# Sample queries' latents by groups of four heads, the first norm's weights apart, and the memory rows behind the first head blocks

## The chip, the cores and the metric

The kernel runs on one core of a Trainium2 chip, in one launch. The metric is device time in microseconds (us), the median of several runs. A profile is one more execution, of which the hardware records every instruction of the engines: PE (TensorE, matrix products; PEld are its weight loads), ACT (ScalarE), DVE (VectorE), POOL (GpSimd) and SP (SyncE, which only starts transfers here).

## What is computed

One inference step of two layers over 256 new prompt rows and 8 sample rows, both of width 2048. Each layer has a mixer (a gated convolution branch and an 8-head latent attention, joined by `w_out`) and a cross-attention into 256 memory rows. All in float32. The lines that matter here:

```python
def rms_norm(x, g):                       # over the 2048 columns of a row
    return x * lax.rsqrt(jnp.mean(x * x, axis=-1, keepdims=True) + EPS) * g

def mixer_sublayer(x, pos, conv_ctx, lp, past):
    hn = rms_norm(x, lp["norm_mix_pre"])
    a, b_glu, g_conv, q_lat, kv_lat, k_pe, g_mla = split_in_proj(hn, lp["w_in"])
    ...
    q = jnp.einsum("bsr,rhe->bshe", rms_norm(q_lat, lp["q_norm_g"]), lp["w_uq"])
    q_nope, q_pe = q[..., :QK_NOPE], rope(q[..., QK_NOPE:], pos)
    ...

def mla_sample_attention(q_nope, q_pe, c_new, kpe_new, c_past, kpe_past, w_uk, w_uv):
    q_lat = jnp.einsum("bqhe,rhe->bqhr", q_nope, w_uk)   # 8 sample rows, 8 heads, 128 -> 256
    s_past = (jnp.einsum("bqhr,bkr->bhqk", q_lat, c_past)
              + jnp.einsum("bqhe,bke->bhqk", q_pe, kpe_past))
    ...

def memory_kv(mem, lp):                   # mem: the 256 memory rows, the same in both layers
    mn = rms_norm(mem, lp["norm_mem"])
    return jnp.einsum("bmd,dhe->bmhe", mn, lp["w_mk"]), jnp.einsum("bmd,dhe->bmhe", mn, lp["w_mv"])
```

## The kernel before

**Units.** The 264 rows (256 prompt, 8 sample) are held with the model dimension on the partitions. Every large weight matrix is read in blocks of 2048 x 128, 1 MB each. A block is one unit: 16 slices of the model dimension, and for each three matmuls, `Ahi` with `whi`, `Alo` with `whi`, `Ahi` with `wlo` (L665 to L667), since each float32 operand is split into two parts of less precision. SP loads a block into one of two places of `stage`; ACT copies its upper part to `whi` (L1297, the line of every ACT copy); DVE subtracts and writes `wlo` (L1891; L1896 for the key's half blocks); then PE works. SP's next load into the same place waits for both parts (`split_hi`, `split_lo`); ACT's next copy waits for PE's end of the unit two before.

**Order of a layer.** Six units for the latents (keys and values, then queries), two half blocks for the shared rotary key, and then the head units, 32 of them, four for each of the 8 heads: the first 2, then for each head four in turn, with the attention pieces between them: `up_products(h)` behind the first, `head_scores(h)` behind the second, `head_turns(h)` (transposes of the softmax, which wait for `p_rdy`) behind the third, `head_values(h)` behind the fourth. Memory keys, output, memory values and cross-attention follow. The loop over layers runs twice. Every engine has its program written out in this order, with semaphores between them.

**Latent queries.** In `head_scores` (L816), two matmuls take the transposed up-projection `wukTS` (128 x 256, copied by ACT from the transposes of `wuk`) as stationary and the 8 sample columns of `qnS` as moving operand, and DVE copies the result to `QLt` (`head_latent`, L2080), with 16 columns for each head. The cached attention reads `QLt` after all heads (L884).

**Start.** PE transposes x as it lands: `xN` comes in four transfers of 512 columns (`x_load`), the 8 sample rows in `xsN`. All ten norm vectors and biases come in ten small transfers of ACT's queue into `prow`, and PE transposes them together (L619) after the tenth; ACT copies them to `parall`. With them ACT and DVE make the operand `Ahi`, `Alo`, without the row factor, which is applied later: the row factor comes from the sums of squares of `xN` (`junk`, L1328), on ACT.

**Queues.** SP issues x, then two weight blocks, then the other latent blocks with one of four pieces of the memory rows `memN` (512 KB) after each. POOL issues the small constants (`dmask`, page table, `cosT`, `sinT`, `cmask`, `cwN` for the convolution's taps), the convolution's state `ctxN` behind the first unit, and `load_up(0, 0)`, the up-projection weights of the first pair of heads, behind the fourth.

Of the kernel before, what the change touches and what calls it, by code (L numbers as in the profile page):

```python
# [89 lines left out]
def build(nc, A, O):  # L90
# [89 lines left out]
    wukTS = at("wukTS", [P, 256], W + 36960)  # L180
# [63 lines left out]
    def C(name, n, first=1, natural=False):  # L244
# [14 lines left out]
    row_load, taps_load = S("row_load"), S("taps_load")  # L259
# [20 lines left out]
    sc_mm, ql_mm, ql_ev, ex_rdy, p_rdy = (C(n, H) for n in ("sc_mm", "ql_mm", "ql_ev", "ex_rdy", "p_rdy"))  # L280
# [26 lines left out]
    qm_rdy, ym_rdy, yex, yr_rdy, ypT_mm, ypT_ev, yo_mm, yo_ev, yoT_mm = (  # L307
        C(n, 1) for n in ("qm_rdy", "ym_rdy", "yex", "yr_rdy", "ypT_mm", "ypT_ev", "yo_mm", "yo_ev", "yoT_mm"))
# [87 lines left out]
    def _(sp):  # L396
# [3 lines left out]
        for q in range(4):  # L400
            w = slice(512 * q, 512 * q + 512)
            sp.dma_start(xN[:, :, w], x_d[:, :, w]).then_inc(x_load[q], 16)
            if q == 0:
                sp.dma_start(xsN[:, :], A["x_sample"].rearrange("b s d -> (b s) d")).then_inc(mem_load, 16)

        for j in range(NST):
# [16 lines left out]
        for l in range(L):  # L423
            for j in range(6):
# [61 lines left out]
    def _(pool):  # L486
# [7 lines left out]
        for t, n in ((cosT, "c_cos"), (sinT, "c_sin"), (cmask, "c_mask")):  # L494
            pool.dma_start(t[:, :], A[n]).then_inc(const_load, 16)
        for l in range(L):
            pool.dma_start(cwN[l][:, :], A["conv_w"][l]).then_inc(taps_load, 16)
        pool.wait_ge(const_load, 16 * 12)

        for l in range(L):  # L500

            wait_apart(pool, unit_done.sem, unit_done.at(l, 1 + l))
# [19 lines left out]
            wait_apart(pool, unit_done.sem, unit_done.at(l, 4))  # L522
# [73 lines left out]
    def _(pe):  # L596
# [20 lines left out]
        pe.wait_ge(row_load, 16 * 10)  # L617
        for l in range(L):
            last = tr(HE[:, l * NPAR:(l + 1) * NPAR], prow[:, l, :], ident[0:NPAR, 0:NPAR])  # L619
        last.then_inc(pro_mm, 1)  # L620
# [5 lines left out]
        pe.wait_ge(pro_dve, 1)  # L626
        x_columns(1, 2, U[0])
        pe.wait_ge(x_load[3], 16)
        pe.wait_ge(pro_act, 1)
        x_columns(0, 3, U[1])  # L630
        pe.wait_ge(pro_dve, 3)
        x_columns(1, 3, HB)

# [6 lines left out]

        pe.wait_ge(pro_act, 3)
        pe.wait_ge(pro_dve, 7)
# [10 lines left out]
        for l in range(L):  # L653
# [112 lines left out]
            def up_products(h):  # L766
# [9 lines left out]
                pe.wait_ge(ql_ev.sem, ql_ev.at(l, h))  # L776
# [22 lines left out]
            def head_scores(h):  # L799
# [37 lines left out]
            for h in range(H - 1):  # L837
# [6 lines left out]
                head_turns(h)  # L844
                unit(u + 3, 3, Ah, Al)
# [123 lines left out]
            unit(U_MK - 1, 1, Ah, Al)  # L969
            head_turns(H - 1)  # L970
            wait_apart(pe, ql_ev.sem, ql_ev.at(l, H))
# [5 lines left out]
            pe.wait_ge(mem_scl, l + 1)  # L977
            memory_columns(0)
# [248 lines left out]
            tr(HC[:, 256:256 + R], doX[:, :], ident[0:R, 0:R]).then_inc(yoT_mm.sem, 1)  # L1227
# [1353 lines left out]
```

## Time and profile before

| | us |
|---|---|
| three runs, median | 1234.44 |
| three runs, lowest and highest | 1232.59, 1239.28 |
| the profiled execution, its own time | 1237.49 |
| its span in the trace | 1235.8 |
| PE busy in the span | 1176.3 |
| ACT busy | 634.2 |
| DVE busy | 881.4 |

The profiled execution had a mean granted TensorE clock of 0.987 of full speed. The span is 1.7 us shorter than its execution's own time, since the trace begins and ends with instructions. A row of the timeline is a stretch of one instruction, or of several alike in a row (x4): its start, its length, the engine, the source line and operation, what it writes and reads, and in brackets how long the engine had stood idle and what released it. Starts are in us from the span's start.

### The profile page before, as it was taken

Reading aid. Unit: us, or ns where it says so; the run is one execution under the profiler, and the core shown is the slowest. Engines: PE = TensorE matmul, PEld = TensorE weight load, DVE = VectorE, ACT = ScalarE, POOL = GpSimd, SP = SyncE. Lnnn points to the kernel's source line nnn. Section 1 sums busy time; section 2 is a strip of 40 time slices with the busy share of each in tenths; the row PEclk is TensorE's granted clock in tenths of the full one; section 3 lists DMA queues with packets and bytes.
Section 4 is the critical chain, followed back from the end, with each engine's and each line's share of the span. In section 5 each row is a group of like instructions: output and inputs, shape, how many; then the busy total and the mean of one; then the engine's idle time right before and its main releaser. Section 6 shows DMA issues by size and latency. Waiting matters only on the chain. (4 is left out here: it accounts for less than half of the span.)

```text
span 1235.8 us, 25117 instructions
## 1 busy us (share of the span) xinstructions
PE 1176.3 (95%) x9862; PEld 1077.8 (87%) x9862; DVE 881.4 (71%) x1521; ACT 634.2 (51%) x1089; POOL 165.5 (13%) x280
## 2 busy tenths in 40 slices
PE   4999999999999999998969999999999999999988
PEld 4998999999777899996859999999986779999867
DVE  5679888888867544666386998888887673448645
ACT  5584444444457444555654644444435664447444
POOL 2200101010344000131002010101013520002200
PEclk8998999999999999999989999999999999999999
DMA  7964646464657466695338657464655765668742
GB/s 217 247 180 126 184 122 185 123 182 129 196 163 220 148 185 186 196 298 197 96 89 216 183 154 217 126 182 124 187 142 145 218 199 154 186 173 244 251 151 71
DMA packets 319257, 216.08 MB, mean 175 GB/s; under 512 B 21653, under 2 KB 300545, under 8 KB 318843
## 3 DMA queue, kind: packets, MB, share of 16 engines
q1 hardware_dynamic: 302304, 166.74, 48.7%
q0 software_dynamic: 16512, 47.73, 12.2%
q8 instruction: 72, 1.18, 0.4%
q14 instruction: 39, 0.31, 0.1%
q10 hardware_dynamic: 330, 0.11, 0.0%
HBM read 209.31 MB, written 7.15 MB: 175 GB/s over the span
## 5 line engine op out<-in xcount | busy, mean ns | idle before, releaser
L1297 ACT ACTIVATE whi<-stage 128x2048 fp32r<-128x2048 f32 (+2 forms) x157 | 272.8, 1739 | 305.6 <-PE U L667 254.8
L1891 DVE TENSOR_TENSOR wlo<-stage,whi 128x2048 fp32r<-128x2048 f32 x138 | 315.8, 2289 | 156.2 <-ACT whi L1297 156.0
L665 PE MATMUL U<-Ahi,whi 128*128 128x264 f32 x1152 | 334.4, 290 | 7.7 <-issue 7.6
L666 PE MATMUL U<-Alo,whi 128*128 128x264 f32 x1152 | 328.6, 285 | 0.0
L667 PE MATMUL U<-Ahi,wlo 128*128 128x264 f32 x1152 | 327.9, 285 | 0.0
L665 PEld LDWEIGHTS U<-Ahi,whi 128*128 128x128 f32 x1152 | 219.3, 190 | 8.5 <-issue 7.8
L666 PEld LDWEIGHTS U<-Alo,whi 128*128 128x128 f32 x1152 | 219.5, 191 | 0.0
L667 PEld LDWEIGHTS U<-Ahi,wlo 128*128 128x128 f32 x1152 | 218.2, 189 | 0.0
L2058 DVE SCALAR_TENSOR_TENSOR acc<-uext,cwall,acc 128x256 f32<-128x256 f32 x464 | 188.5, 477 | 0.1
L665 PE MATMUL U<-Bhi,whi 128*128 128x264 f32 x384 | 109.0, 284 | 0.0
L666 PE MATMUL U<-Blo,whi 128*128 128x264 f32 x384 | 108.8, 283 | 0.0
L667 PE MATMUL U<-Bhi,wlo 128*128 128x264 f32 x384 | 108.7, 283 | 0.0
L681 PE MATMUL U<-Ahi,whi 128*128 128x256 f32 (+1 forms) x320 | 96.3, 301 | 11.5 <-DVE Alo L2416 10.6
L682 PE MATMUL U<-Alo,whi 128*128 128x256 f32 (+1 forms) x320 | 90.8, 284 | 0.0
L683 PE MATMUL U<-Ahi,wlo 128*128 128x256 f32 (+1 forms) x320 | 90.7, 283 | 0.0
L681 PEld LDWEIGHTS U<-Ahi,whi 128*128 128x128 f32 x320 | 61.1, 191 | 17.0 <-issue 10.7
L666 PEld LDWEIGHTS U<-Blo,whi 128*128 128x128 f32 x384 | 72.4, 188 | 0.0
L665 PEld LDWEIGHTS U<-Bhi,whi 128*128 128x128 f32 x384 | 72.3, 188 | 0.0
L667 PEld LDWEIGHTS U<-Bhi,wlo 128*128 128x128 f32 x384 | 72.0, 187 | 0.0
L681 PE MATMUL U<-Bhi,whi 128*128 128x264 f32 x224 | 67.7, 302 | 4.3 <-DVE wlo L1891 3.1
L682 PE MATMUL U<-Blo,whi 128*128 128x264 f32 x224 | 64.2, 286 | 0.0
L683 PE MATMUL U<-Bhi,wlo 128*128 128x264 f32 x224 | 64.0, 286 | 0.0
(432 smaller groups left out, 2171.9 us busy)
## 6 DMA issues: line engine op xcount, KB each, us to landing
stage<-in_w_in SPq DMA_DIRECT2D x76, 1024.0 KB, 5.9
stage<-in_w_out SPq DMA_DIRECT2D x32, 1024.0 KB, 6.2
stage<-in_w_mk SPq DMA_DIRECT2D x8, 1024.0 KB, 6.1
cp<-in_cache_kv_latent POOLq DMA_DIRECT2D x64, 128.0 KB, 3.1
cp<-in_cache_kv_latent SPq DMA_DIRECT2D x64, 128.0 KB, 2.9
stage<-in_w_mv SPq DMA_DIRECT2D x8, 1024.0 KB, 5.7
Kt<-in_cache_mem_k POOLq DMA_DIRECT2D x16, 512.0 KB, 5.3
stage<-in_w_xq SPq DMA_DIRECT2D x8, 1024.0 KB, 7.3
```

Source lines behind the costliest of these rows:

```text
L665: mm(bk[:, 0:cols], whi[:, s, w], hi[:, k, :], start=(k == 0), stop=False)
L666: mm(bk[:, 0:cols], whi[:, s, w], lo[:, k, :], start=False, stop=False)
L667: last = mm(bk[:, 0:cols], wlo[:, s, w], hi[:, k, :], start=False, stop=(k == KC - 1))
L681: mm(o, whi[:, s, w], hi[:, k, :], start=(k == 0), stop=False)
L682: mm(o, whi[:, s, w], lo[:, k, :], start=False, stop=False)
L683: last = mm(o, wlo[:, s, w], hi[:, k, :], start=False, stop=(k == KC - 1))
L1297: return A_(out, in_, ACT.Copy, scale=scale)
L1891: ins = V.tensor_tensor(wlo[:, s, :], stage[:, s, :], whi[:, s, :].bitcast(F32), ALU.subtract)
L2058: ins = V.scalar_tensor_tensor(a, uext[:, k:k + TP], w, a, ALU.mult, ALU.add)
```

## The change

Three parts.

*Latent queries.* Each head's transposed `wuk` goes to a tile of its own, `wukT[h % 4]`, and its 8 sample columns to `qn8`. Behind the scores of heads 3 and 7, PE forms four heads' products with `qn8` as stationary and `wukT` as moving operand, into four groups of partitions of one bank. DVE copies them to `qlS`; PE transposes it in two pieces (`latent_turns`); DVE writes `QLt` for the four heads at once (`latent_columns`). `up_products` waits for ACT's copy, no longer for DVE's. At the end of the heads the first memory columns go ahead of the transposes of `kvT`.

*Start.* The vector `norm_mix_pre` gets a semaphore of its own. PE transposes its 16 rows first, and the other rows behind x; ACT copies them in two later pieces. The first weight block is asked for behind half of x; ACT and DVE split it ahead of the operand's last pieces. Some banks and some evacuations change places.

*Queues.* The four `memN` transfers stand behind the loads of the first two head units. The constants `cosT`, `sinT`, `cmask` and the taps move behind the fifth unit on POOL, `load_up(0, 0)` waits for them, and the state `ctxN` waits for a unit more in layer 0.

```diff
@@ SP
+        load_x(0)
+        sp.dma_start(xsN[:, :], A["x_sample"].rearrange("b s d -> (b s) d")).then_inc(mem_load, 16)
+        load_x(1)
+        load_first(0)
+        load_x(2)
+        load_x(3)
+        load_first(1)
...
-                if l == 0 and j >= 2:
-                    t, w = j % 2, slice((j // 4) * (D // 2), (j // 4 + 1) * (D // 2))
-                    sp.dma_start(memN[t][:, w], mem_d[:, t, w]).then_inc(mem_load, 16)
-            if l == 0:
-                sp.wait_ge(const_load, 16 * 12)
...
+                if l == 0 and j == 1:
+                    for t in range(2):
+                        for w in (slice(0, D // 2), slice(D // 2, D)):
+                            sp.dma_start(memN[t][:, w], mem_d[:, t, w]).then_inc(mem_load, 16)
+                    sp.wait_ge(const_load, 16 * 12)
@@ POOL
-            wait_apart(pool, unit_done.sem, unit_done.at(l, 1 + l))
+            wait_apart(pool, unit_done.sem, unit_done.at(l, 2))
...
-            wait_apart(pool, unit_done.sem, unit_done.at(l, 4))
+            wait_apart(pool, unit_done.sem, unit_done.at(l, 4 if l else 5))
+            if l == 0:
+                for e in range(L):
+                    pool.dma_start(cwN[e][:, :], A["conv_w"][e]).then_inc(taps_load, 16)
+                for t, n in ((cosT, "c_cos"), (sinT, "c_sin"), (cmask, "c_mask")):
+                    pool.dma_start(t[:, :], A[n]).then_inc(const_load, 16)
+                pool.wait_ge(const_load, 16 * 12)
             load_up(0, 0)
@@ PE
-        pe.wait_ge(row_load, 16 * 10)
-        for l in range(L):
-            last = tr(HE[:, l * NPAR:(l + 1) * NPAR], prow[:, l, :], ident[0:NPAR, 0:NPAR])
-        last.then_inc(pro_mm, 1)
+        pe.wait_ge(mix_load, 16)
+        tr(HE[:, 0:KC], prow[0:KC, 0, :], ident[0:KC, 0:KC]).then_inc(pro_mm, 1)
...
-                pe.wait_ge(ql_ev.sem, ql_ev.at(l, h))
+                pe.wait_ge(wkT_ev.sem, wkT_ev.at(l, h))
+                if h == 4:
+                    pe.wait_ge(ql_ev.sem, ql_ev.at(l, 2))
...
-                pe.wait_ge(wkT_ev.sem, wkT_ev.at(l, h + 1))
+                if h % 4 == 3:
+                    pe.wait_ge(wkT_ev.sem, wkT_ev.at(l, h + 1))
+                    for g in range(4):
+                        last = mm(HD[32 * g:32 * g + NB, 256:512], qn8[:, g, :], wukT[g][:, :], start=True, stop=True)
+                    last.then_inc(ql_mm.sem, 1)
+
+            def latent_turns(q):
+
+                pe.wait_ge(ql_ev.sem, ql_ev.at(l, 2 * q + 1))
                 for c in range(2):
-                    last = mm(HD[:, 256 + NB * c:256 + NB * (c + 1)], wukTS[:, c * P:(c + 1) * P], qnS[:, TP:T],
-                              start=True, stop=True)
+                    last = tr(HD[:, 256 + c * P:256 + c * P + R], qlS[:, c * P:(c + 1) * P], ident[0:R, 0:R])
                 last.then_inc(ql_mm.sem, 1)
@@ ACT
-                copy(parall[:, :, :].rearrange("p l n -> p (l n)"), HE[:, 0:L * NPAR]).then_inc(pro_act, 1)
+                copy(parall[:, 0, 0:KC], HE[:, 0:KC]).then_inc(pro_act, 1)
                 for q in range(4):
...
                     raw_upper(0, q, Ahi, G_MIX, par)
+                    if q < 3:
+                        x_evac((6, 8, 10)[q], q + 1, (HC, ST, HB)[q])
                     if q == 0:
-                        x_evac(6, 1, HC)
-                    if q == 2:
                         hi(0, 0)
                 hi(1, 1)
+                act.wait_ge(pro_mm, 11)
+                copy(parall[:, 0, KC:NPAR], HE[:, 2 * KC:KC + NPAR])
+                copy(parall[:, 1, :], HE[:, KC + NPAR:KC + 2 * NPAR]).then_inc(pro_act, 1)
...
+                copy(qn8[:, h % 4, :], HA[:, TP:T])
                 copy(qnS[:, :], HA[:, 0:T]).then_inc(qn_ev.sem, 1)
@@ DVE
-            def head_latent(h):
+            def head_latent(q):
 
-                dve.wait_ge(ql_mm.sem, ql_mm.at(l, h + 1))
-                V.tensor_copy(QLt[:, :, :, h], HD[:, 256:272].rearrange("p (c b) -> p c b", b=NB)).then_inc(ql_ev.sem, 1)
+                dve.wait_ge(ql_mm.sem, ql_mm.at(l, 2 * q + 1))
+                V.tensor_copy(qlS[:, :], HD[0:R, 256:512]).then_inc(ql_ev.sem, 1)
+
+            def latent_columns(q):
+
+                dve.wait_ge(ql_mm.sem, ql_mm.at(l, 2 * q + 2))
+                V.tensor_copy(QLt[:, :, :, 4 * q:4 * q + 4].rearrange("p c b g -> p c g b"),
+                              HD[:, 256:512].rearrange("p (c g x) -> p c g x", c=2, x=32)[:, :, :, 0:NB]
+                              ).then_inc(ql_ev.sem, 1)
```

SP's queue at the start of the program, before. `stage` is a weight block; 128x8x64 is a half block of the rotary key; memN_55 and memN_56 are the two halves of the memory rows:

```order
L402 DMA xN<-in_x_prompt 128x2x512 x3
L407 DMA stage<-in_w_in 128x16x128 x2
L417 DMA stage<-in_w_in 128x16x128 [waits split_lo,split_hi]
L430 DMA memN_55<-in_mem_prompt 128x1024
L417 DMA stage<-in_w_in 128x16x128 [waits split_lo,split_hi]
L430 DMA memN_56<-in_mem_prompt 128x1024
L417 DMA stage<-in_w_in 128x16x128 [waits split_lo,split_hi]
L430 DMA memN_55<-in_mem_prompt 128x1024
L417 DMA stage<-in_w_in 128x16x128 [waits split_lo,split_hi]
L430 DMA memN_56<-in_mem_prompt 128x1024
L417 DMA stage<-in_w_in 128x8x64 [waits split_lo,split_hi,const_load]
L417 DMA stage<-in_w_in 128x8x64 [waits split_lo,split_hi]
```

And in the changed kernel:

```order
L407 DMA xN<-in_x_prompt 128x2x512
L411 DMA stage<-in_w_in 128x16x128
L407 DMA xN<-in_x_prompt 128x2x512 x2
L411 DMA stage<-in_w_in 128x16x128
L429 DMA stage<-in_w_in 128x16x128 [waits split_lo,split_hi] x4
L429 DMA stage<-in_w_in 128x8x64 [waits split_lo,split_hi] x2
L429 DMA stage<-in_w_in 128x16x128 [waits split_lo,split_hi] x2
L448 DMA memN_55<-in_mem_prompt 128x1024 x2
L448 DMA memN_56<-in_mem_prompt 128x1024 x2
L429 DMA stage<-in_w_in 128x16x128 [waits split_lo,split_hi,const_load]
L429 DMA stage<-in_w_in 128x16x128 [waits split_lo,split_hi] x29
```

The first block stands one half of x sooner, and all memory rows stand together between the second head unit's block and the third's, which also takes over the wait for the constants.

PE behind the scores of head 3 in layer 0, before; `sS` are the softmax rows, and U is a unit's bank:

```order
L810 MATMUL HE<-kvS,qnS 128x256
L811 MATMUL HE<-kpeT,qpr 128x256
L816 MATMUL HD<-qnS,wukTS 128x8 [waits wkT_ev]
L816 MATMUL HD<-qnS,wukTS 128x8
L665 MATMUL U<-Ahi,whi 128x264 [waits u_evac,split_lo]
L666 MATMUL U<-Alo,whi 128x264
```

The same place in the changed kernel, where the numbers behind `wukT` are the four tiles and `qn_95` is `qn8`:

```order
L831 MATMUL HD<-wukT_90,qn_95 8x256 [waits wkT_ev]
L831 MATMUL HD<-wukT_91,qn_95 8x256
L831 MATMUL HD<-wukT_92,qn_95 8x256
L831 MATMUL HD<-wukT_93,qn_95 8x256
L677 MATMUL U<-Ahi,whi 128x264 [waits u_evac,split_lo]
L678 MATMUL U<-Alo,whi 128x264
```

The two transposes of the group, behind that head's softmax turns:

```order
L845 MATMUL HE<-ident,sS 128x128 [waits p_rdy]
L845 MATMUL HE<-ident,sS 128x128 x2
L838 MATMUL HD<-ident,qlS 128x104 [waits ql_ev]
L838 MATMUL HD<-ident,qlS 128x104
L677 MATMUL U<-Ahi,whi 128x264 [waits u_evac,split_lo]
```

Two matmuls of 8 columns behind every head's scores became four of 256 columns behind every fourth head's, and two transposes came one unit later.

## Rows read from the trace of the kernel before

**Rows 1.** The page's busy times, share of the span, instructions.
```profile
PE 1176.3 (95%) x9862; PEld 1077.8 (87%) x9862; DVE 881.4 (71%) x1521; ACT 634.2 (51%) x1089; POOL 165.5 (13%) x280
```

**Rows 2.** PE's waits: us in total, times, longest.
```profile
PE HE L824 <- ACT sS L1297: 2.1, 3, 1.0
```

**Rows 3.** Timeline of the start; SPq is SP's issue of transfers.
```profile
3.75 9.14 SPq L407 DMA_DIRECT2D stage<-in_w_in  x2
...
6.16 1.94 PE L607 MATMUL U<-ident,xN 128*128 128x128 f32 x8 [6.16 <-DMA xN<-in_x_prompt]
...
8.03 1.87 PE L615 MATMUL HAB<-ident,xsN 8*128 8x8 f32 x16
...
12.81 0.35 ACT L1297 ACTIVATE parall<-HE 128x220 f32<-128x220 f32 x1 [2.73 <-PE HE L619]
...
22.27 2.28 DVE L1891 TENSOR_TENSOR wlo<-stage,whi 128x2048 fp32r<-128x2048 f32 x1
...
24.77 0.56 PE L665 MATMUL U<-Ahi,whi 128*128 128x264 f32 x1 [7.60 <-issue]
...
26.92 1.91 ACT L1328 ACTIVATE junk<-xN 128x2048 bf16<-128x2048 f32 x1
...
33.26 1.92 ACT L1297 ACTIVATE whi<-stage 128x2048 fp32r<-128x2048 f32 x1 [4.34 <-PE U L667]
```

**Rows 4.** Windows: us, PE busy, PEld, DVE, ACT, POOL, PEclk, DMA share, GB/s.
```profile
26.00:36.00 10.00, 10.00 (x69) 10.00 (x69) 3.25 (x4) 5.55 (x8) 2.28 (x5) 0.80 1.09 315
...
29.00:30.00 1.00, 1.00 (x7) 1.00 (x6) 0.00 (x0) 0.00 (x0) 0.00 (x0) 0.53 1.23 338
...
53.00:62.00 9.00, 9.00 (x76) 8.85 (x75) 8.93 (x15) 3.67 (x7) 5.14 (x7) 1.00 0.64 182
...
105.00:112.00 7.00, 7.00 (x30) 6.35 (x30) 6.90 (x15) 0.99 (x4) 0.00 (x0) 0.51 0.35 97
```

**Rows 5.** Transfers issued from 3.7, then from 24: count, KB, us to landing.
```profile
stage<-in_w_in SPq DMA_DIRECT2D x1, 1024.0 KB, 15.1
...
stage<-in_w_in SPq DMA_DIRECT2D x1, 1024.0 KB, 6.1
```

**Rows 6.** Timeline from the rotary key to head 0's softmax, layer 0.
```profile
65.40 0.69 DVE L1896 TENSOR_TENSOR whi<-stage,whi 128x512 fp32r<-128x512 f32 x1 [3.06 <-ACT whi L1297]
...
79.08 1.92 ACT L1297 ACTIVATE whi<-stage 128x2048 fp32r<-128x2048 f32 x1 [2.24 <-PE U L667]
...
79.18 0.43 DVE L1989 TENSOR_TENSOR qpr<-qpr,cosT 128x264 f32<-128x264 f32 x1
...
89.75 2.29 DVE L1891 TENSOR_TENSOR wlo<-stage,whi 128x2048 fp32r<-128x2048 f32 x1 [2.51 <-ACT whi L1297]
...
103.54 0.46 PE L810 MATMUL HE<-kvS,qnS 128*128 128x128 f32 x2 [1.65 <-DVE qpr L1992]
...
112.94 0.80 ACT L1297 ACTIVATE sS<-sS,sm 128x128 f32<-128x128 f32 x2 [1.92 <-DVE sm L2085]
...
115.06 0.49 PE L824 MATMUL HE<-ident,sS 128*128 128x128 f32 x3
```

**Rows 7.** PE behind the scores of head 0 and head 1, layer 0.
```profile
106.10 1.02 PE L816 MATMUL HD<-qnS,wukTS 128*128 128x8 f32 x4
...
106.98 0.57 PE L665 MATMUL U<-Ahi,whi 128*128 128x264 f32 x1
...
139.17 0.61 PE L816 MATMUL HD<-qnS,wukTS 128*128 128x8 f32 x4
...
139.64 0.37 PE L665 MATMUL U<-Ahi,whi 128*128 128x264 f32 x1
```

**Rows 8.** PE's timeline: transposes of `wuk`, and the cached attention.
```profile
158.10 0.38 PE L778 MATMUL HD<-ident,wuk 128*128 128x128 f32 x2
...
158.32 1.50 PE L783 MATMUL HAB<-qT,wuqR 128*128 128x264 f32 x6
...
339.31 1.05 PE L884 MATMUL HC<-KT,QLt 128*8 128x256 f32 x16 [0.56 <-ACT KTr L1297]
```

More of the change, by code:

```diff
@@ L179, in build @@
     pTS = at("pTS", [P, 384], W + 35424)
-    wukTS = at("wukTS", [P, 256], W + 36960)
+    wukT = [at(f"wukT{g}", [P, 256], o) for g, o in enumerate((W + 36960, W + 24256, B1 + 15 * T * 4, B0 + 15 * T * 4))]
+    qlS = at("qlS", [96 + NB, KVL], W + 36960)
+    qn8 = at("qn8", [P, 4, NB], W + 28544)
     kpO = at("kpO", [P, 2, DR], W + 29184)
@@ L279, in build @@
     qn_mm, qn_ev, kv_mm, kv_ev = C("qn_mm", H), C("qn_ev", H), C("kv_mm", H), C("kv_ev", H)
-    sc_mm, ql_mm, ql_ev, ex_rdy, p_rdy = (C(n, H) for n in ("sc_mm", "ql_mm", "ql_ev", "ex_rdy", "p_rdy"))
+    sc_mm, ex_rdy, p_rdy = (C(n, H) for n in ("sc_mm", "ex_rdy", "p_rdy"))
+    ql_mm, ql_ev = C("ql_mm", 4), C("ql_ev", 4)
     m_rdy = C("m_rdy", 2 * H)
@@ L306, in build @@
     kT_mm, kT_act, kT_dve, ys_mm = (C(n, NB) for n in ("kT_mm", "kT_act", "kT_dve", "ys_mm"))
-    qm_rdy, ym_rdy, yex, yr_rdy, ypT_mm, ypT_ev, yo_mm, yo_ev, yoT_mm = (
-        C(n, 1) for n in ("qm_rdy", "ym_rdy", "yex", "yr_rdy", "ypT_mm", "ypT_ev", "yo_mm", "yo_ev", "yoT_mm"))
+    qm_rdy, ym_rdy, yex, yr_rdy, ypT_mm, ypT_ev, yo_ev = (
+        C(n, 1) for n in ("qm_rdy", "ym_rdy", "yex", "yr_rdy", "ypT_mm", "ypT_ev", "yo_ev"))
+    yo_mm = C("yo_mm", 2)
     xo_hi, xo_lo = C("xo_hi", MH + 1), C("xo_lo", 1)
@@ L399, in _, with load_x, load_first @@
         mem_d = A["mem_prompt"].rearrange("a (t p) d -> p (a t) d", p=P)
-        for q in range(4):
+        def load_x(q):
             w = slice(512 * q, 512 * q + 512)
             sp.dma_start(xN[:, :, w], x_d[:, :, w]).then_inc(x_load[q], 16)
-            if q == 0:
-                sp.dma_start(xsN[:, :], A["x_sample"].rearrange("b s d -> (b s) d")).then_inc(mem_load, 16)
-        for j in range(NST):
+        def load_first(j):
             sp.dma_start(stage[:, j, :].rearrange("p (k n) -> p k n", n=P), w_in[:, 0:KC, COL_KV + P * j:COL_KV + P * (j + 1)]
                          ).then_inc(stage_full[j], 16)
+        load_x(0)
[5 more added lines that the diff above has]
+        load_first(1)
         for c in credited:
@@ L493, in _ @@
         pool.dma_start(ptab[:, :], A["page_table"].rearrange("(a b) g -> a (b g)", a=1)).then_inc(const_load, 16)
-        for t, n in ((cosT, "c_cos"), (sinT, "c_sin"), (cmask, "c_mask")):
-            pool.dma_start(t[:, :], A[n]).then_inc(const_load, 16)
         for l in range(L):
-            pool.dma_start(cwN[l][:, :], A["conv_w"][l]).then_inc(taps_load, 16)
-        pool.wait_ge(const_load, 16 * 12)
-        for l in range(L):
-            wait_apart(pool, unit_done.sem, unit_done.at(l, 1 + l))
+            wait_apart(pool, unit_done.sem, unit_done.at(l, 2))
             for b in range(NB):
@@ L625, in _ @@
         x_columns(0, 2, HD)
-        pe.wait_ge(pro_dve, 1)
-        x_columns(1, 2, U[0])
+        x_columns(1, 2, ST)
         pe.wait_ge(x_load[3], 16)
-        pe.wait_ge(pro_act, 1)
-        x_columns(0, 3, U[1])
+        pe.wait_ge(pro_dve, 2)
+        x_columns(0, 3, HA)
         pe.wait_ge(pro_dve, 3)
         x_columns(1, 3, HB)
+        pe.wait_ge(row_load, 16 * 9)
+        pe.wait_ge(pro_act, 2)
+        for l in range(L):
+            o = KC + l * NPAR
+            last = tr(HE[:, o:o + NPAR], prow[:, l, :], ident[0:NPAR, 0:NPAR])
+        last.then_inc(pro_mm, 1)
         def row_factors():
@@ L844, in _ @@
                 head_turns(h)
+                if h == 3:
+                    latent_turns(0)
                 unit(u + 3, 3, Ah, Al)
@@ L969, in _ @@
             unit(U_MK - 1, 1, Ah, Al)
+            latent_turns(1)
             head_turns(H - 1)
-            wait_apart(pe, ql_ev.sem, ql_ev.at(l, H))
+            pe.wait_ge(mem_scl, l + 1)
+            memory_columns(0)
+            wait_apart(pe, ql_ev.sem, ql_ev.at(l, 4))
             for c in range(2):
@@ L1316, in _ @@
         act.wait_ge(setup_done, 1)
+        copy(sm[:, 13:14], epsv[:, 0:1])
         def row_squares(t):
@@ L1451, in up_copies @@
                 act.wait_ge(wkT_mm.sem, wkT_mm.at(l, h + 1))
-                copy(wukTS[:, :], HD[:, 0:256]).then_inc(wkT_ev.sem, 1)
+                if h % 4 == 0:
+                    act.wait_ge(ql_mm.sem, ql_mm.at(l, h // 2))
+                elif h == 3:
+                    act.wait_ge(st_lat, l * 64 + 16)
+                copy(wukT[h % 4][:, :], HD[:, 0:256]).then_inc(wkT_ev.sem, 1)
                 if h % 2 == 0:
@@ L1949, in _ @@
                 x_evac(7, 0, 2, HD)
-                x_evac(8, 1, 2, U[0])
-                raw_lower(0, 1, Alo, Ahi, G_MIX)
-                x_evac(9, 0, 3, U[1])
-                x_evac(10, 1, 3, HB)
-                raw_lower(0, 2, Alo, Ahi, G_MIX)
                 lo(0, 0)
-                raw_lower(0, 3, Alo, Ahi, G_MIX)
+                x_evac(9, 0, 3, HA)
+                for q in range(1, 4):
+                    raw_lower(0, q, Alo, Ahi, G_MIX)
                 lo(1, 1)
@@ L2133, in _ @@
                 lo(u + 3, 1)
-                head_latent(h)
+                if h == 3:
+                    head_latent(0)
                 glu_product(h + 1)
@@ L2144, in _ @@
                     head_lower(h)
+                    if h == 3:
+                        latent_columns(0)
                     taps(h + 1, 15, 19)
```

24 lines of the change are left out of this document (12 added, 12 removed).

## The prediction, made before the changed kernel ran

> **What bounds the kernel now.** I read the page's busy times first: TensorE (PE) works 95% of the span, DVE 71%, ACT 51% [rows 1], so a gain must either take work off PE or close a gap of PE. The list of PE's waits shows the small ones inside the head blocks, 2.1 us in three waits for the softmax scale [rows 2]; the big one is at the start. The timeline of the start shows it: the parameter copy `parall` begins at 12.81, after 2.73 us of waiting for the transposed parameter rows; DVE's split of unit 0's weights, `wlo`, begins at 22.27 and takes 2.28; and PE begins unit 0 at 24.77 after 7.60 us without work [rows 3]. It then runs at the lower clock, 0.53 in the window 29 to 30 against 1.00 later [rows 4], until about 29.75, because it had stood still. Unit 0's end lets ACT begin the copy `whi` of unit 2 at 33.26 [rows 3]. A warm unit is 48 matmuls, 0.121 us apart, 5.8 us. So unit 2 begins on PE at 33.2 + 5.8 = 39.0.
>
> **Entry.** The first weight block landed at 3.75 + 15.1 = 18.85 [rows 3, 5], behind all 2 MB of x. Now it is asked for behind half of x. The first quarter of x (0.5 MB) was there at 6.16 [rows 3]; behind it come another quarter and the block, 1.6 MB. At the slow rate of the start, (3.2 − 0.5) MB in 18.85 − 6.16 us = 0.21 MB/us, they land at 13.7, at the later 0.315 [rows 4] at 11.2; I take 13. The norm's own transfer is the first of ten, so its transposes can follow x_sample's, which end at 8.03 + 1.87 = 9.9 [rows 3]; the first `Ahi` group then starts near 10.7, where before it came after 12.81 + 0.35. ACT copies the first `whi` from 13.0 to 14.9, DVE needs 2.28 more: 17.2. Unit 0 can begin at 17.2 to 18.4 (its last `Alo` groups are the later bound). That is 6.4 to 7.6 early. For unit 1 and 2 ACT binds: the upper parts, `whi` of unit 1 (to about 23), the two row squares of 1.91 [rows 3] with their reads (to about 27.9), `whi` of unit 2 1.92 (29.8), `wlo` 2.29 (32.1). PE begins unit 2 at about 32.4 instead of 39.0: the program runs **6.6 us early** from here. The lower clock after the start is there before and after and cancels.
>
> **The memory rows.** The four 512 KB transfers of memN were between the latent units' loads. Now they are in SP's queue behind the load of the second head unit and ahead of the third's (the rows of SP's order above), and POOL's loads of the first up-projection weights (1.3 MB) come at the same time. Before, the second head unit's load was asked for after DVE's lower split (`whi<-stage,whi` on DVE) ended at 65.40 + 0.69 = 66.1 [rows 6]; 6.6 early, that is 59.5. From about 61.5, when data flow, 1.05 + 2.10 + 1.05 MB on SP's queue and 1.3 on POOL's, 5.5 MB, go through the same engines. At the 315 GB/s of the window 26 to 36, where the engines were full, that is 17.5 us: the third head unit's weights are there at **79.0**. Before, ACT began to copy them at 79.08, and then it waited 2.24 us for PE, not for the transfer [rows 6]; without the transfer in the way that would be at 72.5. So of the 6.6 us at this place 79.08 − 79.0, nothing, is left. This is a chain and not a pause that PE could take up elsewhere: from 79.08 ACT goes through the context copies and the memory squares to the next `whi`, DVE splits it at 89.75 + 2.29, glu and the taps follow, rope ends near 103.5, and PE, 1.65 us idle, begins the scores of head 0 at 103.54 [rows 6]. PE itself began the third head unit at 79.08 + 5.8 = 84.9; 6.6 early it is there at 78.3 and stands until `wlo` is done, 79.0 + 1.92 + 2.29 = 83.2, about 5 us. Behind it, as behind the 7.60 us of the start, the lower clock costs half of 24.77 to 29.75, 2.5 us. Against that stand the 1.7 us by which 83.2 is ahead of 84.9, and the 1.65 us of idle time, so rope still ends last.
>
> By the Trainium skill, "DMA: Bandwidth & Descriptors", section Specifications, the limit of a core at the HBM is about 358 GB/s, and its section Bandwidth gives 6.15 us for 1 MB, with which this trace agrees (6.1 [rows 5]). By 358 the same 5.5 MB would take 15.4 us, be there at 76.9, and the gain would be 2.1 us more, 1227.2 in all. I stay with the window of the trace.
>
> **Other moved loads.** `cosT`, `sinT`, `cmask`, `cwN` move behind the fifth unit on POOL. They are small; load_up waits for them on POOL and for one unit more, and so is issued near 58 to 63. Its user, the up-products of head 0, follows the third head unit, near 84.9 + 5.8 = 90.7: over 20 us of cover. If it were gone, the 1.3 MB would cost 4 us (at 0.315). The first user of `cosT` is DVE's rope of the shared key at 79.18 [rows 6], 15 us behind its issue. POOL's load of the convolution state starts one unit later too, for a use behind 79. Costed at 0; they are in the bytes above.
>
> **Latent queries.** Before, each head issued two matmuls with 8 columns whose stationary is 128x128. Warm, from their start to the next unit's: 139.64 − 139.17 = 0.47 us [rows 7]; at head 0 of layer 0, slow clock, 106.98 − 106.10 = 0.88. Added at heads 3 and 7: four matmuls with stationary 8 columns and 256 moving ones. The nearest rows are the cache attention's, stationary 8 columns and 256 moving, 16 records in 1.05 us [rows 8]: 8 records are 0.49 to 0.53, I take 0.49. Bounds: 0.24, half of it, if the narrow stationary costs nothing, and 1.0, twice it, at the lower clock: over the four groups +1 or −2 us on the sum. Two transposes of 104 rows: as the two of `wuk`, 158.32 − 158.10 = 0.22 [rows 8]. Per layer heads 1, 2, 4, 5, 6 save 0.47 each, 2.35; head 3 saves 0.47 − 0.49 − 0.22 = −0.24; head 7 0.47 − 0.49, nothing, as its turns lie in a wait like that of [rows 2]. Both layers: 2 × 2.1 = 4.2. Head 0: layer 0 saves the cold 0.88, which counts, since `sS` was ready at 112.94 + 0.80 = 113.74 and PE's turns began 1.3 us later, at 115.06 [rows 6]; in layer 1 the turns wait for `sS` (a wait of 1.0 like those of [rows 2]), about 0.1. Together 1.0. The sixteen extra ACT copies of 8 columns (under 0.2 each) and DVE's fewer, larger ones are hidden: ACT is half idle; if that cover is gone at one head, 0.2. up_products now waits for the `wukT` copy and not for DVE's, which is earlier. Heads 0 and 4 wait for the latent matmuls of the four heads before, done a unit ago. Sum of this part: **5.2 us**.
>
> **Sum.** 0 + 5.2 from the profiled execution's 1237.49 (span 1235.8 and 1.7 around it) gives 1232.3; the median 1234.44 is 3.05 lower, so I forecast 1234.44 − 5.2 = **1229.2 us**. What can be told from no change here is 0.5%, 6.2 us.
>
> **The rivals.**
> - *A, the likeliest, 0.50*: the memory rows bind the third head unit's weights, landing between 76 and 81. Gain 79.08 − landing + 5.2 = 3.3 to 8.3: 1226.1 to 1231.1. For it: the byte count. Against it: single windows ran above 315 (338 in [rows 4]), which shortens it.
> - *B, 0.24*: the memory rows are hidden, because the transfers start earlier than I think, or run faster, landing before 76. Then up to the whole 6.6 + 5.2 = 11.8 is gained: 1222.6 to 1226.1, likeliest 1223.4.
> - *C, 0.15*: as A, but the clock. In the window 105 to 112 it was 0.51 after the 1.65 us idle time [rows 4, 6]; that cost half of 7 us, of which only the 1.3 us between 113.74 and 115.06 reached the end. If PE now waits less ahead of rope and stays fast, it comes to the turns near 111.5, stands still until 113.74, 2.1 to 2.6 us, and the stretch of low clock falls behind them, where PE binds: half of 7 us, less what the turns came sooner, 1.7 to 3.4 us lost, gain 5.2 − 2.6: 1231.8. The Trainium skill, "TensorE: Matmul & The Clock Gate", section HAM oscillation, tells of kernels in which waits for transfers bring the clock down each time; the trace agrees in that each long gap here is followed by such a stretch.
> - *D, slower, 0.11*: one mechanism, the rate of the transfers while the small-packet loads of POOL and the memory rows share the engines. The window 53 to 62, with POOL's weights in it, shows 182 GB/s [rows 4]. By that the 5.5 MB take 30.2 us, landing 91.7, loss 12.6 − 5.2 = 7.4: 1241.8. It turns from gain to loss at a landing of 84.3, and is slower by 0.5% from 90.5. Against it: in that window the engines were busy only 64%, for want of requests.
>
> **How the numbers follow.** Faster by over 0.5% (a gain above 6.2, landing before 78.1): all of B and about a third of A, 0.24 + 0.18 = 0.42. Slower: the part of D beyond 90.5, 0.09. The rest, 0.49, is within 0.5%. The range reaches from B's end, 1222.5, to 1236.0, which takes in A, C and the first of D; about 0.15 is left out. The likeliest case's own range is 1226.1 to 1231.1.
>
> **What would show it.** Unit 0's first matmul at 17 to 18.5 and unit 2's at 32 to 33; the load of the third head unit landing at 77 to 81, with PE idle about 5 us ahead of the unit, near 78 to 83, and its clock down behind; scores of head 0 at about 103.5 as before; a head's latent stretch gone and, at heads 3 and 7, about 0.5 for the four matmuls; everything behind head 0 shifted by 0.4 to 1 and at the end of layer 1's heads by 5. I am wrong if the scores of head 0 start at 97 to 98 (B), if the window 105 to 120 has new idle time with a clock near 0.5 (C), or if they start after 108 (D).

## The result and the profile after

In 20 runs each, the changed kernel took 1233.1 us in the median (1231.22 to 1237.39) and the kernel before 1237.11 (1232.59 to 1241.93). The ratio is 0.9974, with a 95% interval from 0.9963 to 0.9984: 3.2 us faster (2.0 to 4.6; the two medians alone differ by 4.0), where the forecast was 5.2. The median of before was 1237.11 over its 20 runs, 2.7 above that of the three runs known beforehand, so the forecast has to be read as a difference. The profiled execution of the changed kernel spans 1231.4 us, against 1235.8, a difference of 4.4.

PE's busy time fell by 3.3 us against [rows 1], from the page of the changed kernel:

```profile
PE 1173.0 (95%) x9839; PEld 1071.0 (87%) x9839; DVE 880.9 (72%) x1511; ACT 637.2 (52%) x1110; POOL 165.7 (13%) x280
```

The list of PE's waits in the changed kernel (in total, times, longest) shows three that grew or are new. The first is the wait for a unit's `wlo`, 4.9 us once; the second for `cwall`, the convolution's taps, 1.8 us; the third is the softmax wait of [rows 2], 4.0 us in four where it was 2.1 in three:

```profile
PE U L677 <- DVE wlo L1926: 6.4, 5, 4.9
PE HE L845 <- ACT sS L1321: 4.0, 4, 2.0
...
PE U L677 <- DVE cwall L2035: 1.8, 1, 1.8
```

**The start** of the changed kernel, its timeline. The norm's 16 rows are copied at 10.66, where all came at 12.81; the first weight block is split from 13.06; unit 0 begins at 17.70 instead of 24.77 and unit 2 at 31.64 instead of 39.0:

```profile
10.66 0.18 ACT L1321 ACTIVATE parall<-HE 128x16 f32<-128x16 f32 x1 [1.33 <-PE HE L630]
...
13.06 1.90 ACT L1321 ACTIVATE whi<-stage 128x2048 fp32r<-128x2048 f32 x1
...
17.70 0.59 PE L677 MATMUL U<-Ahi,whi 128*128 128x264 f32 x1
...
31.64 0.39 PE L677 MATMUL U<-Ahi,whi 128*128 128x264 f32 x1 [0.16 <-DVE wlo L1926]
```

**The memory rows.** The transfer of the third head unit's block, issued at 66.23, took 14.6 us, by the list of transfers issued from 66 to 67 (count, KB, us to landing). It landed at 80.83, and the 1 MB before it, issued at 59.6, took 9.7:

```profile
stage<-in_w_in SPq DMA_DIRECT2D x1, 1024.0 KB, 14.6
...
stage<-in_w_in SPq DMA_DIRECT2D x1, 1024.0 KB, 9.7
```

The timeline of that stretch: ACT copies the block 0.10 us behind its landing, at 80.93 and not at 79.08 as in [rows 6]; PE stands 1.81 us, then 4.92 us; the scores of head 0 begin at 105.38 instead of 103.54, 1.84 us later, which is just the 1.85 us of the block; `sS` is ready 1.8 us later too, and the turns have to wait 2.05 us for it:

```profile
71.29 2.29 DVE L1926 TENSOR_TENSOR wlo<-stage,whi 128x2048 fp32r<-128x2048 f32 x1 [1.64 <-ACT whi L1321]
73.50 0.67 DVE L2035 COPY cwall<-U 128x496 f32<-128x496 f32 x1
74.22 0.39 PE L677 MATMUL U<-Ahi,whi 128*128 128x264 f32 x1 [1.81 <-DVE cwall L2035]
80.93 1.91 ACT L1321 ACTIVATE whi<-stage 128x2048 fp32r<-128x2048 f32 x1 [7.82 <-PE U L679]
85.22 0.59 PE L677 MATMUL U<-Ahi,whi 128*128 128x264 f32 x1 [4.92 <-DVE wlo L1926]
105.38 0.46 PE L824 MATMUL HE<-kvS,qnS 128*128 128x128 f32 x2 [0.45 <-DVE qpr L2026]
114.71 0.80 ACT L1321 ACTIVATE sS<-sS,sm 128x128 f32<-128x128 f32 x2 [1.84 <-DVE sm L2126]
115.56 0.55 PE L845 MATMUL HE<-ident,sS 128*128 128x128 f32 x3 [2.05 <-ACT sS L1321]
```

The windows of the changed kernel, in the columns of [rows 4]. From 61 to 81 the transfers ran at 322 GB/s, with the engines full: 6.4 MB, of which I had counted 5.5. Behind the 4.92 us of standing still the granted clock was 0.50 of full speed. And between 105 and 112, where it had been 0.51, it was 1.00:

```profile
61.00:81.00 20.00, 17.49 (x147) 16.61 (x145) 12.35 (x13) 9.41 (x14) 3.50 (x5) 1.00 1.08 322
85.00:90.00 5.00, 4.78 (x21) 4.78 (x22) 4.02 (x7) 4.94 (x8) 0.00 (x0) 0.50 0.75 197
105.00:112.00 7.00, 6.62 (x45) 5.74 (x46) 6.86 (x20) 2.31 (x3) 0.00 (x0) 1.00 0.55 150
```

**The heads.** The best way to find where time goes in two programs of one order is to set the same instruction of both beside each other and follow the difference. Start in the changed kernel less start before:

```
                                layer 0   layer 1
shared key's latent turns        -7.04     -1.05
scores of head 0                 +1.84     -2.24
turns of head 0                  +0.50     -2.32
turns of head 1                  +0.11     -2.77
turns of head 2                  -0.33     -3.21
scores of head 3                 -0.32     -3.20
turns of head 3                  -0.22     -3.11
values of head 3                 -0.02     -2.90
up-products of head 4            +0.23     -2.66
turns of heads 4, 5, 6   -0.20, -0.63, -1.04   -3.08, -3.51, -3.94
values of head 7                 -1.04     -3.93
```

A plain head gives 0.39 to 0.45 us from turns to turns, mostly 0.43 or 0.44. Head 3 gives none and takes 0.10 for its four matmuls (about 0.55 instead of the old 0.44), 0.20 for the transposes, and there is one more loss of 0.25 us ahead of head 4: the copy `QLt<-HD` is made by DVE at 220.58, behind a wait for ACT's upper part, and PE, which waits for it since the change, can begin the transposes of `wuk` only at 221.01:

```profile
220.58 0.29 DVE L2119 COPY QLt<-HD 128x64 f32<-128x64 f32 x1
...
221.01 0.41 PE L792 MATMUL HD<-ident,wuk 128*128 128x128 f32 x2
```

Between the latent turns of layer 1 and its scores lies a step of 1.2 us that the change does not make. In the profile of before, ACT waited there for a block that landed late. In the changed kernel's profile it did not, and neither did it in that of the run with the latent part alone, whose loads in layer 1 are those of before. I take it as a chance of the one execution, and the other traces bear this out. Between the values of layer 0's last head and the scores of layer 1's first, where no run changes more than the order of a few short pieces, the lead over this trace of before changes by −0.7 to −3.1 us in eight of the nine runs, and by +0.4 in the ninth. The row of before:

```profile
676.73 1.91 ACT L1297 ACTIVATE whi<-stage 128x2048 fp32r<-128x2048 f32 x1 [1.10 <-DMA stage<-in_w_in]
```

So the account by the two traces is: +0.50 at head 0's turns, −1.54 for the other heads of layer 0, −1.2 by chance, −0.08 and −1.61 for the heads of layer 1, and −0.5 in small pieces behind them, in all −4.4. Without the chance step it is 3.2, as the medians' ratio has it.

### The profile page after: what moved, and what is told of

Read it like the earlier page. It is cut to its first block and busy times, and to the rows that moved or that the text cites. A ratio compares the mean times of both kernels' runs of the same rounds, so it can differ in the third digit from the quotient of the medians.

```text
span 1231.4 us, 25086 instructions
## 1 busy us (share of the span) xinstructions
PE 1173.0 (95%) x9839; PEld 1071.0 (87%) x9839; DVE 880.9 (72%) x1511; ACT 637.2 (52%) x1110; POOL 165.7 (13%) x280
## 5 line engine op out<-in xcount | busy, mean ns | idle before, releaser
L693 PE MATMUL U<-Ahi,whi 128*128 128x256 f32 (+1 forms) x320 | 96.3, 301 | 11.5 <-DVE Alo L2461 10.6
```

The costliest lines, as they stand in the source:

```text
L693: mm(o, whi[:, s, w], hi[:, k, :], start=(k == 0), stop=False)
```

## Experiments

Each run's ratio is its time over that of the kernel before, run beside it; the changed kernel is 0.9974 by that measure. "By the ratios" means the difference of two such ratios, times 1237 us.

**One part at a time: the latent part alone.** The kernel before with the edits of `up_products`, `head_scores`, `latent_turns`, `up_copies`, `head_latent` and `latent_columns`, and nothing else.

> The kernel before with part one alone (latent queries of four heads together). By the trace of the changed kernel the heads behind head 0 give 1.54 us in layer 0 and 1.65 in layer 1, and head 0 of layer 0 up to 0.88 more while its turns are bound by PE: 3.2 to 4.1 us faster than before. Rival: the 0.44 us a head is an effect of other timing, not of the edit; then under 1 us.

1231.84 us in the median, ratio 0.9955 (0.9942 to 0.9968): 5.6 us faster, interval 4.0 to 7.2. The trace shows the mechanism and not all of the size: the heads behind head 0 give 1.58 in layer 0. Head 0 there goes from 0.57 us late at its scores to 0.78 early at its turns, but the next run, without the latent part, does nearly the same (0.99 late, 0.28 early), so only about 0.1 is the latent part's; PE now comes early enough to wait 0.50 us for `sS`:

```profile
106.17 0.53 PE L669 MATMUL U<-Ahi,whi 128*128 128x264 f32 x1
...
114.28 0.33 PE L837 MATMUL HE<-ident,sS 128*128 128x128 f32 x1 [0.50 <-ACT sS L1313]
```

The 4.1 us of the theory lie at the edge of the interval, the rival (under 1 us) far outside. By the ratios this one part is 2.4 us better than the whole change, though the intervals overlap a little: the other two parts together brought nothing and may have cost something.

**The other two parts alone: entry and queues.** The changed kernel with part one undone.

> The changed kernel with part one undone (entry and queues alone). Theory: the memory rows in front of the third head unit's block eat all that the start gives: that block lands at 80.5 to 81, the scores of head 0 begin near 105.4, the whole is within 1 us of before. Rival: the start's 7 us are kept and the latent part costs something elsewhere; then 4 to 7 us faster than before.

1236.61 us, ratio 0.9987 (0.997 to 1.0005): no difference from before that can be told. The start is kept (latent turns of the keys 6.9 us early), PE stands 5.70 us ahead of the third head unit, whose block ACT had been awaiting for 9.02 us, and at head 0's turns 0.3 us are left:

```profile
80.08 1.91 ACT L1305 ACTIVATE whi<-stage 128x2048 fp32r<-128x2048 f32 x1 [9.02 <-DMA stage<-in_w_in]
...
84.38 0.59 PE L673 MATMUL U<-Ahi,whi 128*128 128x264 f32 x1 [5.70 <-DVE wlo L1905]
```

This is the theory: 7 us gained at the start, and given back here. (This trace is 3.3 us ahead of before all through layer 1's heads and 0.2 at the end: so much do single executions scatter behind layer 0.)

**The memory rows early again**, with the rest of the change:

```diff
                     load(l, j, j % NST, block_of(j % NST), w_in[:, ds(l * KC, KC), col:col + P])
+                if l == 0 and j >= 2:
+                    t, w = j % 2, slice((j // 4) * (D // 2), (j // 4 + 1) * (D // 2))
+                    sp.dma_start(memN[t][:, w], mem_d[:, t, w]).then_inc(mem_load, 16)
...
                 if l == 0 and j == 1:
-                    for t in range(2):
-                        for w in (slice(0, D // 2), slice(D // 2, D)):
-                            sp.dma_start(memN[t][:, w], mem_d[:, t, w]).then_inc(mem_load, 16)
                     sp.wait_ge(const_load, 16 * 12)
```

> The changed kernel with the four memory-row transfers back between the latent blocks' loads. Theory (bytes in front of the third head unit): that block lands 4 to 8 us sooner than 80.8, the latent units lose part of it to waits for their own blocks, the scores of head 0 begin at 99 to 103, and the whole is 2 to 6 us faster than the changed kernel, about 1229. Rival (all early bytes bind, wherever they stand): the latent units wait as much as the head unit did, within 1 us of the changed kernel.

1226.92 us, ratio 0.9911 (0.9892 to 0.993): 11 us faster than before and 7.8 by the ratios than the changed kernel, more than the theory's 2 to 6. The third head unit's block is copied at 76.21 without a wait for it, 4.7 us sooner; the price is 2.23 us of waiting ahead of the last latent unit, with a low clock behind it (0.66 in the window 53 to 58), and PE still waits 1.72 us for `cwall` ahead of the third head unit; the scores of head 0 begin at 100.66, inside the forecast. Of the 7.8 us the traces show less: the scores are 4.7 us earlier, and the profiled execution spans 1227.5 us, 3.9 less than the changed kernel's; the interval reaches down to 5.4. The rival, that the same bytes bind wherever they stand, is gone: between 42 and 52 the changed kernel's engines were 53% busy, with room for them.

```profile
53.65 0.39 PE L677 MATMUL U<-Ahi,whi 128*128 128x264 f32 x1 [2.23 <-DVE wlo L1926]
...
76.21 1.91 ACT L1321 ACTIVATE whi<-stage 128x2048 fp32r<-128x2048 f32 x1
```

**The memory rows late**, in four pieces behind the loads of head units 3 to 6, and ACT's squares of them out of the chain, in its idle time of head 0:

```diff
@@ SP
-                if l == 0 and j == 1:
-                    for t in range(2):
-                        for w in (slice(0, D // 2), slice(D // 2, D)):
-                            sp.dma_start(memN[t][:, w], mem_d[:, t, w]).then_inc(mem_load, 16)
-                    sp.wait_ge(const_load, 16 * 12)
+                if l == 0 and 2 <= j < 6:
+                    t, w = (j - 2) // 2, slice((j % 2) * (D // 2), (j % 2 + 1) * (D // 2))
+                    sp.dma_start(memN[t][:, w], mem_d[:, t, w]).then_inc(mem_load, 16)
+                if l == 0 and j == 5:
+                    sp.wait_ge(const_load, 16 * 12)
@@ ACT, behind up_copies(h); removed from its place ahead of unit U_HEAD + 1
+                if l == 0 and h == 0:
+                    act.wait_ge(mem_load, 16 * 5)
+                    act.wait_ge(row_sq, 4)
+                    for t in range(2):
+                        if t:
+                            act.wait_ge(mem_sq, 1)
+                        A_(junkM[:, :], memN[t][:, :], ACT.Square, accum_out=rowq[:, t:t + 1]).then_inc(mem_sq, 1)
+                if l == 0 and h == 1:
+                    act.wait_ge(mem_sq, 2)
+                    A_(rowq[:, 4:6], rowq[:, 0:2], ACT.Sqrt, scale=1.0 / D, bias=epsv[:, 0:1]).then_inc(mem_sq, 1)
```

(`junkM` also goes to another place in memory, since the old one is in use by then.)

> The changed kernel with the memory rows in four pieces behind the loads of head units 3 to 6, and ACT's squares of them moved into its idle time in head 0 (their root into head 1). Theory: the third head unit's block is there at about 73, no stall of 4.9 us, the scores of head 0 begin at 94.9 to 96.5, and the whole is 8.9 to 10.5 us faster than the changed kernel, about 1223.5. Rival (the chain through ACT, DVE and taps binds head 0 as before, not the block): under 3 us faster.

1225.82 us, ratio 0.9907 (0.9885 to 0.9928), 8.3 us faster than the changed kernel by the ratios; its profiled execution spans 1223.3. The block is there at 74.67, PE waits 0.83 us instead of 4.92, and the scores of head 0 begin at 96.53, 8.85 us earlier:

```profile
74.67 1.92 ACT L1321 ACTIVATE whi<-stage 128x2048 fp32r<-128x2048 f32 x1 [4.15 <-DMA stage<-in_w_in]
...
78.96 0.39 PE L677 MATMUL U<-Ahi,whi 128*128 128x264 f32 x1 [0.83 <-DVE wlo L1926]
```

That is just under the theory's 8.9 to 10.5, as the block came at 74.67 and not at 73; the rival (under 3 us) is out.

**The squares late alone.** The ACT edit of the last run, the transfers as the change has them.

> The changed kernel with ACT's squares of the memory rows moved into its idle time in head 0, and the transfers left where the change put them. Theory (the block of the third head unit binds): it still lands at 80.5 to 81, PE still stands 4 to 5 us ahead of that unit, and only the part of the chain behind it gets shorter, by what PE's own work lets it: scores of head 0 at about 104.9 instead of 105.4, the whole within 1 us of the changed kernel. Rival (the squares on ACT are what holds head 0 back): scores 4 us earlier, 3 to 4 us faster.

1230.68 us, ratio 0.9954 (0.9935 to 0.9972). The block is copied at 80.59, as the theory has it, and PE stands 6.55 us; but the time is 2.5 us better than the changed kernel's by the ratios (the intervals overlap) and 3.0 by the spans (1228.4), the scores of head 0 begin at 103.42, 2.0 us sooner, and head 0's turns begin at 112.62, 2.9 us sooner:

```profile
84.88 0.59 PE L677 MATMUL U<-Ahi,whi 128*128 128x264 f32 x1 [6.55 <-DVE wlo L1926]
...
112.62 0.33 PE L845 MATMUL HE<-ident,sS 128*128 128x128 f32 x1 [1.14 <-ACT sS L1321]
```

Neither theory has it right. The late block holds the unit, and behind the unit the squares on ACT hold `wlo`, rope and softmax. About 1 us of the 2.9 is the clock: here it fell during the standing still at about 81 and was back by 88, so that the unit behind took 7.4 us instead of 8.4 (84.88 to 92.24, and 85.22 to 93.60).

**Part three undone whole.** The kernel before with the entry and the latent part: memory rows, constants, taps, the state `ctxN` and first up-projection weights as early as before.

> The changed kernel with part three undone whole: memory rows between the latent blocks, constants and first up-projection weights early on POOL, as before. Theory (only the place of the memory rows matters): as the run with the rows early, 1226 to 1229, the scores of head 0 at 100 to 101.5. Rival (POOL's moved loads cost or save something of their own): more than 2 us away from that run, with PE's waits in the latent units longer since POOL's loads share the engines with the memory rows.

1231.01 us, ratio 0.995 (0.993 to 0.9969), which is still 3.0 us faster than the changed kernel by the ratios. It is 4.8 us slower than the run with the rows early by the ratios, although the memory rows stand at the same place. The rival is right, and first at a place that I had not looked at. PE waits 5.05 us for the third quarter of x, and unit 0 begins at 22.13 instead of 17.70 (18.00 in the run with the rows early):

```profile
18.03 0.69 PE L619 MATMUL HD<-ident,xN 128*128 128x128 f32 x2 [5.05 <-DMA xN<-in_x_prompt]
...
22.13 0.59 PE L677 MATMUL U<-Ahi,whi 128*128 128x264 f32 x1
```

So the constants' move, which I costed at nothing, is worth about 4.4 us at unit 0: the taps, cosine, sine and mask are out of the way of x and the first block. The entry's reorder gives 24.77 − 22.13 = 2.6 us there, but does not keep them. The block of the fourth unit, asked for at 29.82, takes 10.0 us to land, against 5.8 in the run with the rows early. The eight transfers of the state `ctxN` (120 KB each), which part three lets wait one unit longer, start beside it at 29.89; that they are the cause fits, but no run moves them alone. ACT copies the block only at 40.20, PE waits 2.08 us, and the clock is low behind it (0.57 in the window 44 to 48):

```profile
40.20 1.92 ACT L1321 ACTIVATE whi<-stage 128x2048 fp32r<-128x2048 f32 x1 [3.35 <-issue]
...
44.49 0.59 PE L693 MATMUL U<-Ahi,whi 128*128 128x264 f32 x1 [2.08 <-DVE wlo L1926]
```

At the shared key's latent turns this run stands at 58.49, where before had 58.04 and the run with the rows early 50.83. So in this trace nothing is left of the start's 7 us without the moved queues, and what the run gains on before comes from the latent part: 5.5 us by the spans, where the latent part alone had 5.6.

**The softmax of head 0.** The changed kernel with DVE's row maximum ahead of the last six taps, and the reciprocal ahead of the weight split, in head 0 alone:

```diff
+                if h == 0:
+                    taps(h, 19, 25)
+                    head_max(h)
+                    taps(h, 25, CW)
+                    taps_end(h)
+                    head_recip(h)
+                else:
                     taps(h, 19, CW)
                     taps_end(h)
                     head_max(h)
...
                 glu_product(h + 1)
-                head_recip(h)
+                if h:
+                    head_recip(h)
```

> The changed kernel with the row maximum of head 0 ahead of the last six taps and the reciprocal ahead of the weight split, nothing else. Theory (softmax chain of head 0 on DVE holds PE there, 2.05 us in layer 0 and 1.33 in layer 1, and hides what the latent part saves at head 0): 2.5 to 3.4 us faster than the changed kernel, about 1230. Rival (the wait moves to the weight split behind): under 1 us.

1229.77 us, ratio 0.995 (0.9931 to 0.997), 3.0 us faster than the changed kernel by the ratios, as the theory has it. The interval is wide (0.5 to 5.3), so that the rival is put aside by the trace and not by the times alone. PE goes into the turns at 112.34 without a wait, and then waits 0.30 us for the weight split that came later:

```profile
112.34 0.49 PE L845 MATMUL HE<-ident,sS 128*128 128x128 f32 x3
113.13 0.39 PE L677 MATMUL U<-Ahi,whi 128*128 128x264 f32 x1 [0.30 <-DVE wlo L1926]
```

**All of it together**: rows and squares late, the same DVE edit, and the copy `latent_columns(0)` ahead of head 3's eighth tap instead of behind `head_lower`.

> The version with the memory rows and squares late, and two edits on DVE: the copy of the four heads' latent columns ahead of the wait for ACT's upper part in head 3, and in head 0 the row maximum ahead of the last six taps and the reciprocal ahead of the weight split. Expected: the 0.25 us at head 4 gone in both layers (0.5), the 2.05 us wait ahead of head 0's turns under 0.5 in layer 0 and the 1.33 us under 0.4 in layer 1, and no stretch of low clock behind it: 3 to 5 us faster than the version without them, 1221 to 1223. Rival (the next weight split comes later by what DVE does first, and PE waits there): under 1 us.

1221.24 us (1220.2 to 1223.37), ratio 0.9881 (0.986 to 0.9902): 14.7 us faster than before and 11.5 than the changed kernel by the ratios, and 3.2 faster than the version with rows and squares late, inside the expected 3 to 5. This is the fastest version. Its profile page: PE works 1168.2 us, 8.1 less than before, and no stretch of low clock is left between 17 and 125 us. The wait for `sS` is 0.6 in all:

```profile
PE 1168.2 (96%) x9839; PEld 1066.8 (87%) x9839; DVE 880.6 (72%) x1511; ACT 639.5 (52%) x1112; POOL 165.3 (14%) x280
...
PE HE L845 <- ACT sS L1321: 0.6, 2, 0.3
```

The 0.25 us ahead of head 4 are gone: between the values of head 3 and of head 4 it gains 0.42 us on the kernel before (11.25 to 11.67 early), where the changed kernel gained 0.16 (0.02 to 0.18).

## Why the prediction came out as it did

**The start** came as forecast in size: unit 0 at 17.70 (17.2 to 18.4 forecast), unit 2 at 31.64 (32.4), where before had 39.0; at the shared key's latent turns 7.0 us were gained, not 6.6. Its cause was half right. I put it down to the entry's reorder. The run with part three undone shows that 4.4 us of it at unit 0 need the constants' move, and that without part three the rest is gone by the shared key's latent turns. The prediction had these among the loads "costed at 0"; that step failed, though its error did not reach the sum, as the sum of the start was taken from the block's landing. The low clock did not cancel either. In the changed kernel the matmuls of unit 0 are 0.22 us apart only until 18.5 and 0.12 behind it, and from there the clock is 1.00 up to 80 us, where before it ran low from 24.77 to 29.75. That changed unit 1's start, not unit 2's, which waits for ACT, as forecast; ACT was 0.5 us sooner at its copy (27.36) than I had added up.

**The memory rows** did what the prediction says in mechanism, place and pause: the third head unit's block late, PE standing 4.92 us ("about 5 us"), the low clock behind, rope and scores shifted by just what the block was. **The step that failed** is the size of this term, which the prediction put at nothing: the block landed at 80.83, not at 79.0, so the term is a loss of 1.84 and not 0. The mean rate was right, 322 GB/s against 315 assumed. By the estimate from the Trainium skill's 358 ("DMA: Bandwidth & Descriptors", section Specifications) the block would have been there at 76.9; the trace decides against it for the mean of this stretch, though it ran at 396 GB/s from 70 to 74. The bytes were wrong: 6.4 MB moved between 61 and 81. I left out the store of the latents (0.26 MB, it is in the list of transfers at 63.78) and what the next block's load took of the engines from 73.6 on, which is most of the other 0.65 MB. The next load goes out as soon as the second head unit is split, whether or not the one ahead of it has landed.

**The wait for the taps** (1.81 us at 74.22) was not in the prediction. `cwall` stands on DVE behind the split of the second head unit's block, and that block took 9.7 us. It is the same cause, earlier in the chain, and costs nothing at the end, as the third block comes later still.

**Head 0.** The term was 0.88 + 0.1 us, on the ground that PE was 1.3 us behind `sS` in layer 0. That held only with the low clock of before. In the changed kernel the clock was 1.00 there, PE came at 113.5 and waited 2.05 us for `sS`. So the latent saving is hidden there, and instead 1.34 of the 1.84 us came back, which is the low clock's cost at this place; the run without the latent part got 1.27 back at the same place. Rival C was close on the waiting time, 2.05 us where it had 2.1 to 2.6, and wrong about what would follow: no stretch of low clock came behind it in this execution.

**The other heads.** 4.2 us forecast, 1.54 + 1.61 = 3.15 measured. A head gives 0.44, not 0.47 (−0.3 in all); the four matmuls cost 0.55 and not 0.49, the transposes 0.20 to 0.22 as forecast; and the wait ahead of head 4, 0.25 in each layer, was declared "done a unit ago". That was the second error: PE's transposes are done a unit ago, but the DVE copy behind them stands in a queue behind the wait for ACT's upper part, and PE waits for the copy.

The sum was 0 + 5.2. What came is −1.84 + 1.34 + 3.15 and 0.1 at head 0 of layer 1, which makes 2.75, and 0.5 behind the heads that I can't tell from chance: 3.2. So 1.84 us were lost by the memory rows' term and 1.05 by that of the other heads. That the total is off by only 2.0 is in part luck: head 0 gave 1.44 where the sum had 1.0, by another mechanism, and the 0.5 was in no term.

## What to carry to other kernels

A transfer put ahead of another in a queue is paid by the first block behind it, so ask not when the moved one is needed but which block is next in line and what hangs on it; 2.1 MB, which no engine needed for 20 us, cost the 7 us of the start here, and left PE a wait of only 0.83 us when they went in four pieces behind later blocks, with their reader moved too. Two parts of a change may also need each other: the new order of the start kept nothing of its gain without the moved constants and state. Count in such a sum every transfer that can start in the stretch, the next one of the same queue too. A gain at the start lives only as long as every chain behind it has slack: follow it through to the first place where another engine's chain (here ACT's squares and DVE's softmax of the first head) ends last, and move that too.

## What the runs showed of the hardware

- What a pause of PE does to its clock is not settled by the pause's length alone. After 1.65 us ahead of head 0's scores the kernel before ran at 0.51 [rows 4], while the changed kernel had 1.81 and 2.05 us of idle time with the clock at 1.00 behind both. In the run with the rows late the same 2.05 us was followed by a low stretch, and so in the run with the rows early (2.04 us). In the run with part three undone 1.34 us ahead of head 0's scores were enough (0.76 in the window 105 to 112). The rows of the run with the rows late, the pause and the window behind it:

```profile
106.70 0.55 PE L845 MATMUL HE<-ident,sS 128*128 128x128 f32 x3 [2.05 <-ACT sS L1321]
...
108.00:112.00 4.00, 4.00 (x23) 4.00 (x23) 4.00 (x6) 1.38 (x4) 0.00 (x0) 0.61 0.66 180
```

- Small transfers at a busy start cost at least their bytes: taps, cosine, sine and mask are 0.7 MB, which is 2.4 us at the 298 GB/s of the window 12 to 17 in the run with part three undone, and 3.4 at 0.21 MB/us. PE came to x's third quarter 4.4 us later with them ahead (18.03, and 13.60 in the changed kernel), in one trace each; about 0.5 us of it was there before they were asked for, as PE's first transposes began at 7.22 and not at 6.76.
- A transfer of 1 MB that took 5.9 to 6.1 us alone took 14.6 us behind 2.1 MB of its own queue, while 1.6 MB of POOL's went through the same engines.
- The engines were full in both of these windows of the changed kernel, and the rates differ: 396 GB/s from 70 to 74, when the memory rows in pieces of 4 KB went beside POOL's weights (DMA share 1.03), and 291 from 78 to 81, when weight blocks in pieces of 512 bytes went alone (1.19).
